# Fourier mixer of a two-layer diffusion backbone: three pairs of banks for the channel products, copies placed around the norm, second token block by channel groups

## The chip, the cores and the metric

The kernel runs as one program on the 8 cores of one Trainium2 chip. Each core computes 1024 tokens with the whole set of weights: cores 0 and 4 take one sample each, the other six share the 16 prompts (four blocks of 256 tokens per core, some of them empty). No core talks to another. The metric is the device time of the slowest core in microseconds (us); the median of three runs of the kernel before is 1312.28 us (1312.13 to 1312.91).

## What is computed

Two layers, each with a half-step SwiGLU FFN, a mixer and a second half-step FFN. Every one of these takes a normalised and modulated input. The mixer of the second layer, where the change lies, is the real part of a 2-D DFT over positions and over the 256 channels of each of four groups, and then a linear map:

```
def fourier_mix(h, w_out):
    bsz, t, _ = h.shape
    hg = h.astype(jnp.float32).reshape(bsz, t, FOURIER_GROUPS, D_MODEL // FOURIER_GROUPS)
    f = jnp.fft.fft2(hg, axes=(1, 3), norm='ortho').real
    return f.reshape(bsz, t, D_MODEL).astype(h.dtype) @ w_out

hh = modulate(rms_norm(x, g[1]), mod[:, 3], mod[:, 4])
x = x + mod[:, 5][:, None, :] * fourier_mix(hh, w_out_c)
```

## The kernel before, in words

Activations lie transposed: X is [channel in 128s, token], float32, in two blocks of 512 tokens (t = 0, 1); H holds the modulated input of the next product in bf16. The FFNs are `ffn(0)` to `ffn(3)`; `ffn(2)` stands just ahead of this mixer and `ffn(3)` behind it. Each engine runs one long program in a fixed, hand-written order, and semaphores tie them together: TensorE (PE) makes the products, VectorE (DVE) and ScalarE (ACT) share the copies out of PSUM and the norms, GpSimd (POOL) issues the weight loads into RING, four slots of 1 MB, and SyncE (SP) issues the loads that need no cast, among them the two DFT tables.

PSUM is used as eight banks PS[0..7] of 512 float32 columns, or as four pairs PP[0..3]; PP[2] is PS[4] and PS[5], which the down products of an FFN use in turn.

`mixer1` is the mixer of the second layer. Its stages on PE:

- `channel(n)`, n = 0 to 15, one for each of 8 token tiles of 128 (tt) and each of 2 pairs of groups (gp): four matmuls of 258 columns with the channel table CS1, into a pair of banks. A copy to AB (kept in HID) follows. Here gp = 0 uses PP[0] and DVE copies it, gp = 1 uses PP[1] and ACT copies it, so `channel(n)` waits for the copy of `channel(n - 2)`. s_fm counts the products, s_fcd and s_fca the copies of DVE and ACT.
- Products 0 to 7 need only the first block of 512 tokens, whose norm was finished inside `ffn(2)`. Products 8 to 15 need the norm of the second block: the squares and their sum over channels (`square`, `added`), one matmul with ones that adds over partitions (`ss_added`, line 419, between products 1 and 2), the root on ACT (`rsqrt`), then eight pieces of `normed` on DVE into three buffers TMP and of `hmod` on ACT into H. Copies and pieces alternate on both engines.
- Between products 7 and 8 stand three `ada` steps (ADA_FOU): 32 matmuls of one column each with a slab of modulation weights. Each step waits for the small addition (MOD) that DVE makes for the one before. When PE is done with such a slab, POOL may load the next thing into its slot: the second half of the output weights after the first step, and the first two slabs of `ffn(3)` after the others.
- `middle(tb)` (line 765) and `position(tb, g)` (line 758): the products with the tables CT and STt over all 1024 positions. They come after a wait for both tables (s_ft) and for all 16 copies. The tables are issued by SP when the last down product of `ffn(2)` is done, as they lie over its weights.
- `out_proj(1)` ends the mixer.

Of the kernel before, what the change touches and what calls it, by code (L numbers as in the profile page):

```python
# [9 lines left out]
AF = mybir.ActivationFunctionType  # L10
# [94 lines left out]
ADA_PS = {(0, 11): 4, (0, 14): 5}  # L105

ROOTS_AT = {3: 0, J_END[1] + 3: 4}

NORMS_AT = {3: 2, 7: 3, 32: 6, 37: 7}

# [59 lines left out]
def build():  # L170
# [33 lines left out]
    H = sb("H", [128, 8, T], BF16)  # L204
# [61 lines left out]
    AB = view(hid, 0, [8, 4, 288], BF16)  # L266
# [104 lines left out]
    def pe_program(e):  # L371
# [94 lines left out]
        def out_block(l, t, d):  # L466

            o = l * 16 + t * 8 + d
            filled(("out", l, d // 4))
            if l == 1 and d == 0:  # L470
                q.wait_ge(s_fcd, 8 + 8 * (t + 1))
                q.wait_ge(s_fmid, 4 * (t + 1))
                q.wait_ge(s_xup, 48)
            if l == 0 and d == 0:
                q.wait_ge(s_aob, 14 + 2 * t)
                q.wait_ge(s_yb, 4)
            if l == 0 and t == 0:
                if d >= 4:
                    q.wait_ge(s_ox, d - 3)
            else:  # L480
                q.wait_ge(s_ox, o - 1)
            w = slab(("out", l, d // 4))
            for k in range(8):
                ins = e.matmul(PS[OUT_PS[o]], w[:, k, (d % 4) * 128:(d % 4) * 128 + 128], mixed_rows(l, k, t),  # L484
                               start=k == 0, stop=k == 7)
            ins.then_inc(s_om, 1)
# [253 lines left out]

        def channel(n):

            tt, gp = n // 2, n % 2
            if n >= 2:
                q.wait_ge(s_fca if gp else s_fcd, n // 2)
            for g in range(2):
                for cc in range(2):
                    ins = e.matmul(PS[2 * gp + g][:, 0:258], H[:, 4 * gp + 2 * g + cc, tt * 128:(tt + 1) * 128],
                                   CS1[:, 2 * gp + g, cc, :], start=cc == 0, stop=cc == 1)
            ins.then_inc(s_fm, 1)  # L750

        def position(tb, g):

            i = tb * 4 + g
            q.wait_ge(s_fcd, 8 + 2 * (i - 1) if i >= 2 else 8)
            for part, tab in enumerate((CT, STt)):
                for tt in range(8):
                    ins = e.matmul(PP[i % 2][:, tk(part)], AB[:, tt, g, part * 128:(part + 1) * 128], tab[:, tt, tk(tb)],  # L758
                                   start=tt == 0, stop=tt == 7)
            ins.then_inc(s_fm, 1)  # L760
# [7 lines left out]
        def mixer1():  # L768
            b1 = NORM[1, 1] + 1
            q.wait_ge(s_h, 8 * b1)  # L770
            q.wait_ge(s_cs, 16)
            for n in range(8):
                channel(n)
                if n == 1:
                    ss_added(b1)
            q.wait_ge(s_rs, 2 * b1 + 1)
            for ls in ADA_FOU:
                ada(*ls)
            q.wait_ge(s_h, 8 * (b1 + 1))
            for n in range(8, 16):  # L780
                channel(n)
            q.wait_ge(s_ft, 32)
            q.wait_ge(s_fcd, 8)
            q.wait_ge(s_fca, 8)
            q.wait_ge(s_adad, ADA_N[ADA_FOU[-1]] + 1)
            for tb in range(2):
                middle(tb)
                for g in range(4):
                    position(tb, g)
            out_proj(1)  # L790
# [21 lines left out]
    def act_program(e):  # L812
        q = Eng(e)

        def act(out, in_, func, bias=None, scale=None):
            kw = {}
            if bias is not None:
                kw["bias"] = bias
            if scale is not None:
                kw["scale"] = scale  # L820
            return e.activation(out=out, in_=in_, func=func, **kw)  # L821

        def square(b, c, sem_x, value):
            q.wait_ge(sem_x, value)
            if b in ADDED:
                q.wait_ge(s_ss, SS_END[b] if b % 2 == 0 else SS_END[b - 1])
                q.wait_ge(s_sqa, 7 * ADDED.index(b) + (0 if c < 2 else max(1, c - 2)))
                act(SQF[c % 2], X[:, b % 2, c, :], AF.Square).then_inc(s_sq, 1)
                return
            if b > 0:  # L830
                q.wait_ge(s_ss, SS_END[b] if b - 1 in ADDED else SS_END[b - 1] + c + 1)
            act(SQ[:, c, :], X[:, b % 2, c, :], AF.Square).then_inc(s_sq, 1)

        def rsqrt(b):
            q.wait_ge(s_ss, SS_END[b + 1])
            q.wait_ge(s_tm, 8 * (b - 1))
            act(RS[b % 2], PS[6 + b % 2], AF.Ln, bias=EPSC, scale=1.0 / D).then_inc(s_rs, 1)
            q.wait_ge(s_rs, 2 * b + 1)
            act(RS[b % 2], RS[b % 2], AF.Exp, scale=-0.5).then_inc(s_rs, 1)
# [15 lines left out]
        def ffn(fi):  # L855
            l, sub = fi // 2, (fi % 2) * 2
            p0 = fi * NP
            n = 0
            if fi == 0:
                for p in range(4):  # L860
                    silu(p)
                for c in range(4):
                    square(1, c, s_x[1], 16)
                silu(4)
                for c in range(4, 8):
                    square(1, c, s_x[1], 16)
                n = 5
            rsqrt(NORM[l, sub] + 1)
            silu(p0 + n)
            hmod(l, sub, 1, 0, 3)  # L870
            silu(p0 + n + 1)
            hmod(l, sub, 1, 3, 6)
            silu(p0 + n + 2)
            hmod(l, sub, 1, 6, 8)
            for p in range(n + 3, NP):
                silu(p0 + p)
            if fi == 3:
                return
            nl, nsub = ((0, 1), (1, 0), (1, 1))[fi]
            nb = NORM[nl, nsub]  # L880
            for d in range(8):
                square(nb, d, s_xup, fi * 16 + d + 1)
            square(nb + 1, 0, s_xup, fi * 16 + 9)
            rsqrt(nb)
            q.wait_ge(s_um, (fi + 1) * NP)
            for d in range(1, 8):
                square(nb + 1, d, s_xup, fi * 16 + 9 + d)
                if d in (1, 2):
                    hmod(nl, nsub, 0, 4 * (d - 1), 4 * d)
# [114 lines left out]
            out_proj(0)  # L1004

        def channel(n):
            q.wait_ge(s_fm, n + 1)
            q.wait_ge(s_dn, 48)
            act(AB[:, n // 2, 2:4, 0:258], PP[1][:].rearrange("p (g n) -> p g n", g=2)[:, :, 0:258], AF.Identity).then_inc(s_fca, 1)

        def position(tb, g):
            i = 4 * tb + g
            q.wait_ge(s_fm, 16 + 5 * tb + g + 2)
            q.wait_ge(s_fcd, 8 + 2 * (i - 1))
            act(ODD[i % 2], PP[i % 2][:, 512:1024], AF.Identity).then_inc(s_odd, 1)

        def middle(tb):
            for g in range(4):
                q.wait_ge(s_fcd, 8 + 8 * tb + 2 * g + 2)
                act(H[32 * g:32 * g + 1, 4 + g, tk(tb)], PS[6 + tb][32 * g:32 * g + 1, :], AF.Identity).then_inc(s_fmid, 1)  # L1020

        def mixer1():
            rsqrt(NORM[1, 1] + 1)
            for i in range(4):
                channel(2 * i + 1)
                hmod(1, 1, 1, 2 * i, 2 * i + 2)
            for n in range(9, 16, 2):
                channel(n)
            for tb in range(2):
                for g in range(4):  # L1030
                    position(tb, g)
                middle(tb)
            out_proj(1)
# [20 lines left out]
    def dve_program(e):  # L1054
# [406 lines left out]
        def mixer1():  # L1461
            b1 = NORM[1, 1] + 1
            q.wait_ge(s_dn, 48)
            for i in range(4):
                channel(2 * i)
                normed(b1, 2 * i, 2 * i + 2)
            for ls in ADA_FOU:
                ada(*ls)
            for n in range(8, 16, 2):
                channel(n)  # L1470
            q.wait_ge(s_fm, 16)
            for tb in range(2):
                for g in range(4):
                    q.wait_ge(s_odd, 4 * tb + g + 1)
                    even, odd = PP[g % 2][:, 0:512], ODD[g % 2]
                    tt_(H[:, g, tk(tb)], even, odd, ALU.add).then_inc(s_fcd, 1)
                    tt_(H[:, 4 + g, tk(tb)], even, odd, ALU.subtract).then_inc(s_fcd, 1)
            out_proj(1)

        def channel(n):  # L1480
            q.wait_ge(s_fm, n + 1)
            e.tensor_copy(out=AB[:, n // 2, 0:2, 0:258], in_=PP[0][:].rearrange("p (g n) -> p g n", g=2)[:, :, 0:258]).then_inc(s_fcd, 1)

        setup()
        ada(*ADA_PRO[0])
# [367 lines left out]
```

## Time and profile before

The profiled execution took 1313.49 us; the span of its slowest core, core 5, is 1311.9 us.

| quantity of core 5 | value |
|---|---|
| span, first to last instruction | 1311.9 us |
| PE busy | 1213.6 us (93%) |
| DVE busy | 557.7 us (43%) |
| ACT busy | 418.4 us (32%) |
| POOL busy | 118.4 us (9%) |
| share of PE in the chain that ended last | 81% |
| share of DMA in that chain | 7% |
| largest lines of that chain | L381 (gate and up products) 44%, L455 (down products) 23% |

The page gives busy times of the engines over the whole span. The stage of this change is some 22 us of it, so it is read from the timelines of the engines, the granted clock and the DMA queues in that stretch. In these, a row groups instructions of one form that follow each other, and what stands in brackets is how long the engine was idle before and who released it.

### The profile page before, as it was taken

What the parts mean: (1) busy time and instruction counts of PE and PEld (TensorE: products, weight loads), DVE (VectorE), ACT (ScalarE), POOL (GpSimd) and SP (SyncE); (2) the same over time, 40 slices, a digit from 0 to 9 for tenths busy, and PEclk for the clock granted to TensorE, in tenths of its full rate; (3) what the DMA queues carried; (4) which work ended last, traced back from release to release, by engine and by line L of the source; (5) the groups of instructions that cost most, each with busy time, mean ns of one, the idle gap of its engine ahead of it and who ended that gap; (6) DMA issues with size and microseconds to landing.
All of it is one profiled execution on the core that took longest, in us unless ns stands there. A gap on an engine that the chain in (4) does not pass through costs nothing.

```text
span 1311.9 us, 17481 instructions; the slowest of 8 cores (1297.9 to 1311.9 us)
## 1 busy us (share of the span) xinstructions
PE 1213.6 (93%) x6414; PEld 562.0 (43%) x6414; DVE 557.7 (43%) x840; ACT 418.4 (32%) x598; POOL 118.4 (9%) x170
## 2 busy tenths in 40 slices
PE   1699999999786689999899999999997999999999
PEld 1244444444342344444344444444444544444444
DVE  1133422345985755355536443445644253422111
ACT  3351111237775875411111341111134254111100
POOL 1001000012251010001100001100000000010000
PEclk8699999999897889999989999999998999999999
DMA  9969966314425277589981058897315335983011
GB/s 179 202 114 161 172 115 115 74 17 101 109 41 94 52 133 144 84 144 149 170 151 33 0 97 151 156 167 153 65 32 165 61 64 92 164 143 68 17 56 57
DMA packets 27938, 139.75 MB, mean 107 GB/s; under 512 B 5072, under 2 KB 5328, under 8 KB 15952
## 3 DMA queue, kind: packets, MB, share of 16 engines
q0 software_dynamic: 22096, 121.12, 53.9%
q1 hardware_dynamic: 5760, 17.52, 3.9%
q8 instruction: 53, 0.87, 0.3%
q14 instruction: 29, 0.24, 0.1%
HBM read 251.33 MB, written 8.40 MB: 198 GB/s over the span
## 4 chain that ended last, share of the span: by engine, by line
PE 81%; DMA 7%; ACT 4%; DVE 3%; issue 3%; POOL 0%; DVEq 0%; ACTq 0%; POOLq 0%
PE pp L381 44%; PE pp L455 23%; DMA RING<-wgu 5%; PE pp L484 4%; DMA RING<-wada 2%; PE pp L758 2%; ACT SCR L821 2%; PE pp L645 1%; PE pp L622 1%; PE pp L554 1%; PE pp L533 1%; PE pp L508 1%; PE pp L628 1%; PE pp L391 1%; ACT HID L821 1%
## 5 line engine op out<-in xcount | busy, mean ns | idle before, releaser
L381 PE MATMUL pp<-H,RING 128*128 128x512 bf16 x2880 | 639.9, 384 | 13.2 <-DMA RING<-wgu 11.5
L381 PEld LDWEIGHTS pp<-H,RING 128*128 128x128 bf16 x2880 | 283.2, 99 | 361.0 <-issue 44.6
L821 ACT ACTIVATE SCR<-pp 128x512 f32<-128x512 f32 (+1 forms) x226 | 150.6, 668 | 522.3 <-PE pp L381 475.3
L455 PE MATMUL pp<-HID,WD 128*128 128x512 bf16 x1408 | 306.3, 379 | 0.0
L1058 DVE TENSOR_TENSOR HID<-SCR,pp 128x512 bf16<-128x512 f32 x176 | 121.0, 688 | 363.6 <-PE pp L381 363.3
L455 PEld LDWEIGHTS pp<-HID,WD 128*128 128x128 bf16 x1408 | 137.1, 98 | 164.3
L1061 DVE SCALAR_TENSOR_TENSOR X<-pp,COEF,X 128x512 f32<-128x512 f32 x96 | 71.9, 751 | 216.5 <-PE pp L455 191.5
L821 ACT ACTIVATE SCR<-X 128x512 bf16<-128x512 f32 (+1 forms) x96 | 58.8, 625 | 218.1 <-DVE X L1061 188.1
L1061 DVE SCALAR_TENSOR_TENSOR SCR<-RING,SCF,SCR 128x512 f32<-128x512 bf16 x133 | 99.6, 749 | 8.7 <-DVE SCR L1061 0.5
L821 ACT ACTIVATE H<-SCR,MOD,COEF 128x512 bf16<-128x512 f32 x96 | 71.7, 805 | 21.8 <-DVE MOD L1058 15.4
L1058 DVE TENSOR_TENSOR SCR<-X,SCR 128x512 f32<-128x512 f32 x96 | 62.2, 686 | 20.9 <-ACT SCR L821 19.3
L1517 POOL DMA_DIRECT2D RING<-wgu x44 | 23.5, 534 | 393.4 <-PE pp L381 255.5
L391 PE MATMUL pp<-SC,RING 128*128 128x1 bf16 x544 | 16.2, 164 | 37.1 <-DMA RING<-wada 33.6
L1517 POOL DMA_DIRECT2D RING<-wada x36 | 19.7, 549 | 312.3 <-PE pp L381 229.5
L622 PE MATMUL pp<-RING,SB 128*128 128x256 bf16 (+1 forms) x160 | 25.1, 290 | 23.5 <-DVE HID L1343 12.2
L1058 DVE TENSOR_TENSOR SCR<-SCR 128x512 f32<-128x512 f32 (+1 forms) x61 | 41.9, 686 | 4.8 <-ACT SCR L821 2.5
L484 PE MATMUL pp<-H,RING 128*128 128x512 bf16 x160 | 39.7, 381 | 0.0
L645 PE MATMUL pp<-SCR,HID 128*128 128x256 bf16 (+1 forms) x224 | 34.2, 282 | 0.3 <-DVE HID L1058 0.3
L1527 POOL DMA_DIRECT2D WD<-wdn x44 | 23.5, 538 | 114.3 <-PE pp L455 76.1
L391 PEld LDWEIGHTS pp<-SC,RING 128*128 128x128 bf16 x544 | 16.0, 98 | 40.1 <-issue 38.5
L821 ACT ACT_TABLE_LOAD x22 | 28.2, 1283 | 14.4 <-PE pp L411 4.3
L554 PE MATMUL pp<-H,RING 128*128 128x512 bf16 x128 | 32.2, 391 | 0.1
(108 smaller groups left out, 649.4 us busy)
## 6 DMA issues: line engine op xcount, KB each, us to landing
RING<-wgu POOLq DMA_DIRECT2D x44, 1024.0 KB, 13.3
RING<-wada POOLq DMA_DIRECT2D x36, 1024.0 KB, 10.4
WD<-wdn POOLq DMA_DIRECT2D x44, 512.0 KB, 16.0
RING<-win POOLq DMA_DIRECT2D x5, 1024.0 KB, 9.2
X<-xin SPq DMA_DIRECT2D x2, 2048.0 KB, 15.8
RING<-wout POOLq DMA_DIRECT2D x4, 1024.0 KB, 9.9
yout<-X SPq DMA_DIRECT2D x16, 256.0 KB, 2.0
RING<-btab POOLq DMA_DIRECT2D x4, 896.0 KB, 8.6
```

Of the source, the lines that this page charges most:

```text
L381: ins = e.matmul(out, wv[:, k, cols], H[:, k, tk(t)], start=k == 0, stop=k == 7)
L391: ins = e.matmul(PS[ADA_PS.get((l, s), 7)][:, cc:cc + 1], w[:, k, cc * 128:(cc + 1) * 128], SC[:, k:k + 1], start=k == 0, stop=k == 7)
L455: ins = e.matmul(PS[4 + g % 2], WD[:, f, d * 128:(d + 1) * 128], HID[:, f, tk(t)], start=f == 0, stop=f == NF - 1)
L484: ins = e.matmul(PS[OUT_PS[o]], w[:, k, (d % 4) * 128:(d % 4) * 128 + 128], mixed_rows(l, k, t), start=k == 0, stop=k == 7)
L554: ins = e.matmul(PS[QK_PP[u] * 2 + half], w[:, k, c0:c0 + 128], H[:, k, tk(t)], start=k == 0, stop=k == 7)
L622: e.matmul(S[:, h, a, cols], SB2[:, own, :], tb[:, h, var, e0 + cols.start:e0 + cols.stop], start=a == 0 and i == 0, stop=False)
L645: ins = e.matmul(PS[4 + ci % 2][:, h * 256 + cols.start:h * 256 + cols.stop], Vz[:, jt, j, h * 64:h * 64 + 128], EB[n % 3][:, h, a, cols], ...
L758: ins = e.matmul(PP[i % 2][:, tk(part)], AB[:, tt, g, part * 128:(part + 1) * 128], tab[:, tt, tk(tb)], start=tt == 0, stop=tt == 7)
L821: return e.activation(out=out, in_=in_, func=func, **kw)
L1058: return e.tensor_tensor(out=out, in0=in0, in1=in1, op=op)
L1061: return e.scalar_tensor_tensor(out=out, in0=in0, scalar=scalar, in1=in1, op0=op0, op1=op1)
L1517: e.dma_start(out=dst, in_=src).then_inc(s_ring[s], 16)
```

## The change

The channel products take three pairs of banks in turn (PP[n % 3]) in place of two, so `channel(n)` waits for the copy of `channel(n - 3)`. Who copies is no longer set by the group pair but by two lists, CH_ACT (7 products) and CH_DVE (9 products). ACT copies product 0 ahead of its last square in `ffn(2)`, products 1 and 2 ahead of the root, 6 and 7 between the root and the eight pieces of `hmod`, which now stand in one run; DVE copies 3, 4 and 5 ahead of its eight pieces of `normed`. The matmul with ones moves behind product 4. For the second token block the products go by group pair, gp = 0 for the four token tiles and then gp = 1, and each waits only for the half of the norm that it reads. The counts that later stages wait for follow the lists.

```diff
+CH = [(tt, gp) for tt in range(4) for gp in range(2)] + [(tt, gp) for gp in range(2) for tt in range(4, 8)]
+CH_ACT = (0, 1, 2, 6, 7, 12, 14)
+CH_DVE = (3, 4, 5, 8, 9, 10, 11, 13, 15)
+NFA, NFD = len(CH_ACT), len(CH_DVE)
...
         def channel(n):
 
-            tt, gp = n // 2, n % 2
-            if n >= 2:
-                q.wait_ge(s_fca if gp else s_fcd, n // 2)
+            tt, gp = CH[n]
+            if n in (2, 5):
+                q.wait_ge(s_xup, 48)
+            if n >= 3:
+                if n - 3 in CH_ACT:
+                    q.wait_ge(s_fca, CH_ACT.index(n - 3) + 1)
+                else:
+                    q.wait_ge(s_fcd, CH_DVE.index(n - 3) + 1)
+            if n >= 8:
+                q.wait_ge(s_h, 8 * (NORM[1, 1] + 1) + 4 * gp + 4)
             for g in range(2):
                 for cc in range(2):
-                    ins = e.matmul(PS[2 * gp + g][:, 0:258], H[:, 4 * gp + 2 * g + cc, tt * 128:(tt + 1) * 128],
+                    ins = e.matmul(PS[2 * (n % 3) + g][:, 0:258], H[:, 4 * gp + 2 * g + cc, tt * 128:(tt + 1) * 128],
...
             for n in range(8):
                 channel(n)
-                if n == 1:
+                if n == 4:
                     ss_added(b1)
             q.wait_ge(s_rs, 2 * b1 + 1)
             for ls in ADA_FOU:
                 ada(*ls)
-            q.wait_ge(s_h, 8 * (b1 + 1))
             for n in range(8, 16):
                 channel(n)
             q.wait_ge(s_ft, 32)
-            q.wait_ge(s_fcd, 8)
-            q.wait_ge(s_fca, 8)
+            q.wait_ge(s_fcd, NFD)
+            q.wait_ge(s_fca, NFA)
...
+                if fi == 2 and d == 7:
+                    channel(0)
                 square(nb + 1, d, s_xup, fi * 16 + 9 + d)
...
         def mixer1():
+            channel(1)
+            channel(2)
             rsqrt(NORM[1, 1] + 1)
-            for i in range(4):
-                channel(2 * i + 1)
-                hmod(1, 1, 1, 2 * i, 2 * i + 2)
-            for n in range(9, 16, 2):
-                channel(n)
+            channel(6)
+            channel(7)
+            hmod(1, 1, 1, 0, 8)
+            channel(12)
+            channel(14)
...
             q.wait_ge(s_dn, 48)
-            for i in range(4):
-                channel(2 * i)
-                normed(b1, 2 * i, 2 * i + 2)
+            for n in (3, 4, 5):
+                channel(n)
+            normed(b1, 0, 8)
             for ls in ADA_FOU:
                 ada(*ls)
-            for n in range(8, 16, 2):
+            for n in CH_DVE[3:]:
                 channel(n)
```

## Rows read from the trace of the kernel before

**Rows 1.** Spans of the cores: span, mean granted clock of TensorE.
```profile
core 5: 1311.9 us, clock 0.965
core 6: 1307.2 us, clock 0.969
```

**Rows 2.** Timeline of PE, core 5: start, length (us), line, operands, count [idle before].
```profile
995.01 1.06 PE L748 MATMUL pp<-SCR,H 128*128 128x258 bf16 x8
997.89 0.38 PE L419 MATMUL pp<-SCR,ONESB 128*128 128x512 bf16 x1 [1.82 <-DVE SCR L1058]
...
1005.63 0.98 PE L391 MATMUL pp<-SC,RING 128*128 128x1 bf16 x32
1007.20 0.94 PE L391 MATMUL pp<-SC,RING 128*128 128x1 bf16 x32 [0.58 <-DVE MOD L1058]
...
1009.37 3.59 PE L748 MATMUL pp<-SCR,H 128*128 128x258 bf16 x16
...
1014.87 1.06 PE L748 MATMUL pp<-SCR,H 128*128 128x258 bf16 x8 [0.45 <-DVE HID L1482]
1016.87 2.03 PE L765 MATMUL pp<-WD,HID 128*97 128x512 bf16 x8 [0.95 <-ACT HID L821]
```

**Rows 3.** Timeline of ACT, core 5: last square, root, copies (HID), pieces of hmod (H).
```profile
996.18 0.63 ACT L821 ACTIVATE SCR<-X 128x512 f32<-128x512 f32 x1 [4.12 <-DVE X L1061]
998.37 0.69 ACT L821 ACTIVATE SCR<-pp,SM 128x512 f32<-128x512 f32 x1 [1.55 <-PE pp L419]
...
1000.73 1.52 ACT L821 ACTIVATE H<-SCR,MOD,COEF 128x512 bf16<-128x512 f32 x2 [0.47 <-DVE SCR L1058]
1002.16 0.58 ACT L821 ACTIVATE HID<-pp 128x516 bf16<-128x516 f32 x1
1002.64 1.50 ACT L821 ACTIVATE H<-SCR,MOD,COEF 128x512 bf16<-128x512 f32 x2
```

**Rows 4.** Timeline of DVE, core 5: last sum, a copy, two pieces of normed, MOD.
```profile
997.05 0.69 DVE L1058 TENSOR_TENSOR SCR<-SCR 128x512 bf16<-128x512 f32 x1 [0.42 <-ACT SCR L821]
997.66 0.69 DVE L1482 CAST HID<-pp 128x516 bf16<-128x516 f32 x1
999.95 1.29 DVE L1058 TENSOR_TENSOR SCR<-X,SCR 128x512 f32<-128x512 f32 x2 [1.59 <-ACT SCR L821]
...
1006.90 0.15 DVE L1058 TENSOR_TENSOR MOD<-pp,PAR 128x4 f32<-128x4 f32 x1
```

**Rows 5.** Stretches of 1 us, core 5: busy by engine, PEclk (granted clock), DMA share, GB/s.
```profile
1009.00:1010.00 1.00, 1.00 (x24) 0.80 (x21) 0.16 (x1) 0.00 (x0) 0.21 (x1) 0.57 0.64 82
...
1012.00:1013.00 1.00, 0.96 (x6) 0.49 (x4) 0.54 (x1) 0.00 (x0) 0.00 (x0) 0.72 0.88 156
```

**Rows 6.** Timeline of PE on core 7: products 8 to 15.
```profile
1002.07 7.27 PE L748 MATMUL pp<-SCR,H 128*128 128x258 bf16 x32
```

**Rows 7.** Granted clock on core 7 in one stretch, columns as in Rows 5.
```profile
1007.70:1008.70 1.00, 0.82 (x5) 0.33 (x4) 0.13 (x1) 0.60 (x1) 0.00 (x0) 0.82 0.95 147
```

**Rows 8.** Issues: second table and output weights (KB, us to landing), timelines of SP, POOL.
```profile
WD<-stab SPq DMA_DIRECT2D x1, 2048.0 KB, 13.7
995.64 0.42 SPq L1641 DMA_DIRECT2D WD<-stab  x1
1007.16 0.53 POOL L1517 DMA_DIRECT2D RING<-wout  x1 [55.84 <-PE pp L391]
```

**Rows 9.** DMA queues, core 5, from 1002 to 1008 us: packets, MB, share of 16 engines.
```profile
q1 hardware_dynamic: 164, 2.42, 101.8%
```

**Rows 10.** The same view from 50 to 58 us: the load of X beside weight loads.
```profile
q1 hardware_dynamic: 84, 1.38, 53.3%
q0 software_dynamic: 90, 0.66, 47.0%
```

**Rows 11.** Issue of that load of X, and the queues from 46 to 48 us.
```profile
43.84 0.33 SPq L1623 DMA_DIRECT2D X<-xin  x1
...
q0 software_dynamic: 41, 0.34, 105.0%
```

More of the change, by code:

```diff
@@ L470, in out_block @@
             if l == 1 and d == 0:
-                q.wait_ge(s_fcd, 8 + 8 * (t + 1))
+                q.wait_ge(s_fcd, NFD + 8 * (t + 1))
                 q.wait_ge(s_fmid, 4 * (t + 1))
@@ L754, in position @@
             i = tb * 4 + g
-            q.wait_ge(s_fcd, 8 + 2 * (i - 1) if i >= 2 else 8)
+            q.wait_ge(s_fcd, NFD + 2 * (i - 1) if i >= 2 else NFD)
             for part, tab in enumerate((CT, STt)):
@@ L1006, in channel @@
         def channel(n):
+            tt, gp = CH[n]
             q.wait_ge(s_fm, n + 1)
             q.wait_ge(s_dn, 48)
-            act(AB[:, n // 2, 2:4, 0:258], PP[1][:].rearrange("p (g n) -> p g n", g=2)[:, :, 0:258], AF.Identity).then_inc(s_fca, 1)
+            act(AB[:, tt, 2 * gp:2 * gp + 2, 0:258], PP[n % 3][:].rearrange("p (g n) -> p g n", g=2)[:, :, 0:258],
+                AF.Identity).then_inc(s_fca, 1)
         def position(tb, g):
@@ L1013, in position @@
             q.wait_ge(s_fm, 16 + 5 * tb + g + 2)
-            q.wait_ge(s_fcd, 8 + 2 * (i - 1))
+            q.wait_ge(s_fcd, NFD + 2 * (i - 1))
             act(ODD[i % 2], PP[i % 2][:, 512:1024], AF.Identity).then_inc(s_odd, 1)
@@ L1018, in middle @@
             for g in range(4):
-                q.wait_ge(s_fcd, 8 + 8 * tb + 2 * g + 2)
+                q.wait_ge(s_fcd, NFD + 8 * tb + 2 * g + 2)
                 act(H[32 * g:32 * g + 1, 4 + g, tk(tb)], PS[6 + tb][32 * g:32 * g + 1, :], AF.Identity).then_inc(s_fmid, 1)
         def mixer1():
+            channel(1)
+            channel(2)
             rsqrt(NORM[1, 1] + 1)
-            for i in range(4):
-                channel(2 * i + 1)
-                hmod(1, 1, 1, 2 * i, 2 * i + 2)
-            for n in range(9, 16, 2):
-                channel(n)
+            channel(6)
[3 more added lines that the diff above has]
+            channel(14)
             for tb in range(2):
@@ L1480, in channel @@
         def channel(n):
+            tt, gp = CH[n]
             q.wait_ge(s_fm, n + 1)
-            e.tensor_copy(out=AB[:, n // 2, 0:2, 0:258], in_=PP[0][:].rearrange("p (g n) -> p g n", g=2)[:, :, 0:258]).then_inc(s_fcd, 1)
+            e.tensor_copy(out=AB[:, tt, 2 * gp:2 * gp + 2, 0:258],
+                          in_=PP[n % 3][:].rearrange("p (g n) -> p g n", g=2)[:, :, 0:258]).then_inc(s_fcd, 1)
         setup()
```

## The prediction, as it was written before the changed kernel ran

> **What bounds the kernel now.** I read the spans of the cores first: core 5 is the slowest by 4.7 us [rows 1], so the time is that of core 5, and what another core wins counts nothing. On its page TensorE (PE) is busy 93% of the span and makes 81% of the chain that ended last. In the stage of this change that is different, and the timelines show it. From the first channel product to the first product with the tables 21.86 us pass (995.01 to 1016.87) [rows 2]. The 64 matmuls, the three ada steps and the sum with ones are not enough work for that. The reader should see three parts in the chain: (a) from 995.0 the norm of the second block (last square, last sum, sum with ones, root) [rows 2 to 4]; (b) to 1007, eight pieces of norm, alternating with copies on both engines, and behind them on DVE the small addition MOD at 1006.90, for which the second ada step waits [rows 2, 4]; (c) from 1009.37, products 8 to 15, which wait for copies and for a slow clock [rows 2, 5]. Everything after 1016.87 is dense PE work and should move as a block, and so should the loads that it releases.
>
> The profiled execution took 1313.49 us around a span of 1311.9; the median of the runs is 1312.28, so it stands 1.21 above the median. I sum against the profiled execution and take the saving off the median.
>
> **Part a: start of the norm.** Product 0 ends at about 995.6 (995.01, three spacings of 0.11, one matmul of 0.27), so ACT copies it from 995.7. Copies are 0.48 from start to start of the next instruction (1002.16 to 1002.64) [rows 3], so the square can start at 996.18, which is when it starts now. Cost zero to 0.1. Product 2 waits for the last update of X, which releases that same square, and so starts at about 996.15; product 3 waits for copy 0 (free at 996.4). Product 4 waits for copy 1, which ACT makes behind the square (996.75 to 997.35), so PE starts it at 997.5 and has issued it at 997.95. The sum with ones stands behind it now; it started at 997.89 [rows 2] and will at 997.95 to 998.05. So the new place costs about 0.1. ACT's copy 2 fits into its present idle 1.55 us ahead of the root [rows 3]. DVE has 997.66 to 999.95 for copies 3, 4 and 5, at 0.6 each from start to start (997.05 to 997.66) [rows 4]; product 5 is done at 998.7, so copy 5 ends at about 999.6, ahead of the root. Covered, with 0.4 to spare. If it did not fit, each tenth would go to the norm. Nothing is won here.
>
> **Part b: norm and ada.** Products 6 and 7 wait for copies 3 and 4 on DVE and end at about 999.7. ACT copies them from 999.8 to 1000.8, while DVE makes its first piece (now 999.95 to 1000.65); the first piece of hmod starts at 1000.73 [rows 3] and then at 1000.85. Eight pieces in one run are 0.71 apart (1000.73 to 1002.16 for two). Now four of the eight 0.48-us copies lie among them, three of them ahead of the last pair. The last piece of DVE waits for a free TMP, so for five pieces of ACT: 1000.85 + 4 x 0.71 + 0.8 = 1004.5. It ends at 1005.2. The first ada step has no such wait: it stands behind product 7 and runs from 999.7 to 1000.7, where it now runs at 1005.63. So DVE's MOD comes at 1005.2 in place of 1006.90: **minus 1.7**. From MOD to product 8 are two ada steps, 2.47 us now (1006.90 to 1009.37) [rows 2, 4], and they stay: product 8 starts at 1007.7. The norm is done before that, so the split of its wait by group pairs hides nothing and costs nothing. Bounds: minus 1.2 if the copies around the root delay the norm by 0.5, minus 1.9 if not at all.
>
> **Part c: products 8 to 15.** Now 7.50 us from the first to the table products (1009.37 to 1016.87) [rows 2]. The last 0.95 is the wait for the last copy. Two terms decide. With copies the limit, DVE has six of the eight; 0.6 each gives 4.8 us for eight products. With the clock at its low level (1.2 GHz, granted 0.5), a matmul takes about 0.22 from start to start (sixteen in 3.59 us), so a product takes 0.88, longer than a copy, and a third pair of banks wins nothing. On core 5 the granted clock fell at 1009.1 and rose at 1012.6 (0.57 and 0.72 in those two stretches) [rows 5], 3.2 us after product 8 started; on core 7 it rose 6.0 us after (0.82 in the stretch from 1007.7, product 8 at 1002.07) [rows 6, 7]. PE will be emptier ahead of product 8 than now, with nothing between 1000.7 and 1005.5, so I take a low clock at its start, for the mean of these two, 4.6 us: 5.2 products. The other 2.8 go at 0.6: 1.7 us. Then 1.2 for the end of the last matmul, the copy and the waits on both sides. Sum 7.5, so **no saving** in part c; table products could start at 1015.2. With 3.2 us low: 3.6 products, 4.4 x 0.6 = 2.6, sum 7.0 (1014.7). With 6.0: 7.9 (1015.6). With no low clock 6.0 (1013.7).
>
> The Trainium skill (TensorE: Matmul & The Clock Gate, "A second HAM failure mode: psum-queue depth-cycling") says that short idle times between groups of matmuls, from cycling through PSUM, make the clock swing between its two levels. By it, a third pair of banks could leave PE at full clock. The rows disagree in part: the clock on core 5 is down in dense work too.
>
> **What is moved past: the loads.** Each ada step that PE finishes gives up a slot, and POOL then issues the next load. The second half of the output weights is issued at 1007.16 [rows 8], 0.5 after the first ada step. It will be at about 1001.2. But the tables are then in flight: the second was issued at 995.64 and landed 13.7 later, at 1009.34 [rows 8], and the table products wait for it. Now the two hardly meet. I price the meeting from the only long overlap of the kinds of queue: beside weight loads the SP queue moved 1.38 MB in 8 us, 0.17 MB per us, with 53% of the engines [rows 10]; alone it moves 2.42 MB in 6 us, 0.40 [rows 9]. The small writes at the end take 1.3 us (data mostly done at 1008, landing 1009.34). If the weights start 1.1 us after their issue (1002.3), 2.4 MB of tables are left: at 0.17 they land at 1017.5, at 53% of 0.40 at 1015.0. A newcomer to busy engines may start later: X, issued at 43.84, moved nothing up to 48 [rows 11]. With 3.2 us of lag, 1.5 MB are left at 1004.4: landing 1012.8 to 1014.5. So tables land between 1012.8 and 1017.5, and the middle, about 1015, is just when the copies are done. The two weight loads of ffn(3) are issued 0.7 to 1.7 earlier and queue behind; they are not needed for 50 us.
>
> The Trainium skill (DMA: Bandwidth & Descriptors, "Queues, rings and completion order") says that each DMA engine takes turns between its queues, a packet at a time. The 84 and 90 packets side by side [rows 10] agree; it speaks against moving the ada step ahead of the tables' landing.
>
> **Sum.** Part a +0.1 (inside part b's 1000.85), part b -1.7, part c 0, tables 0 to +2.3, taken at +0.1: table products at 1015.3 in place of 1016.87, **-1.6 us**. Profiled 1311.9; median **1310.7**.
>
> **Rivals.** (1) *The clock stays high in part c.* For it: PE has products almost without a gap from 995 to 999.7. Against: in front of product 8 it has only one-column matmuls. Then copies are ready at 1013.7, but the tables must have landed too; with an early landing of 1013 the table products start at 1013.8, -3.1 us: 1309.2. (2) *The tables land late.* The output weights take half of the engines at once and the tables move at 0.17: 1017.5 and 0.15 of waiting, +0.8. The point from which it costs is a landing after 1015.2, and after 1016.7 the kernel is slower than before. PE would then be idle for over 2 us, and after an idle time of 1.82 us [rows 2] its clock went down to half on this core; a low level that lasts 3.4 us, as from 1009.1 to 1012.6 [rows 5], would lose 1.7 of table products. Together +2.5: 1314.8; without the clock +0.8: 1313.1. (3) *It doesn't do what it says.* Copies 3 to 5 push the norm back by 0.5 to 1 and the clock is low for 6 us: -0.6: 1311.7, which lies with the forecast.
>
> **How the numbers follow.** Forecast with (3): 0.62, own range 1310.0 to 1312.0. Rival (1) 0.18. Rival (2) 0.20, half of it with the clock. The range for 8 in 10 reaches from 1308.9 to 1313.6. A measurement can tell about 0.2% (2.6 us) from no change. Faster by more than that (below 1309.7): most of (1), 0.17. Slower by more (above 1314.9): 0.08 of (2). The rest, 0.75, is within 0.2%.
>
> **What would show it.** Part a: the sum with ones within 0.2 us of 2.9 after the first channel product. Part b: first ada step 4.7 after it, the second at 10.5, product 8 at 12.7 (now 14.4). Part c: 7 to 8 us from product 8 to the table products, DVE's copy the releaser. Rival 2: the releaser is the DMA of the tables, and their landing is more than 15 us after the issue. Rival 1: the granted clock is 1.0 over products 8 to 15. I am wrong if core 5 isn't the slowest any more, or if the rest doesn't move as a block.

## The result, and the profile after

Changed against before, the ratio of the times is **1.0021, 95% interval 1.0014 to 1.0027**: the change costs about 2.7 us of 1313. Medians of 32 runs each are 1315.73 us (changed) and 1313.21 us (before). The forecast was a gain of 1.6 us and a median of 1310.7. The sign was wrong. Of 33 executions of the changed kernel 5 fell into a slower state of the chip, in which one die or both show a lower clock, and the ratio leaves such executions out; in the other 28 core 5 is the slowest in 11, core 4 in 10, core 6 in 6 and core 7 in 1.

The profiled execution of the changed kernel took 1313.65 us, with a span of 1312.1 us. The page shows next to nothing of it, except one new line in the chain that ended last: the DFT sine table (WD<-stab), with 2%.

```profile
span 1312.1 us, 17367 instructions; the slowest of 8 cores (1299.1 to 1312.1 us)
...
PE pp L386 44%; PE pp L460 23%; DMA RING<-wgu 5%; PE pp L489 4%; DMA RING<-wada 2%; PE pp L770 2%; ACT SCR L832 2%; DMA WD<-stab 2%; PE pp L627 1%; PE pp L650 1%; PE pp L559 1%; PE pp L633 1%; PE pp L538 1%; PE pp L513 1%; ACT L832 1%
```

The spans of the cores, changed kernel (span, mean granted clock). In this execution core 4 is the slowest; core 5 was in [rows 1].

```profile
core 1: 1299.1 us, clock 0.982
...
core 3: 1311.6 us, clock 0.967
core 4: 1312.1 us, clock 0.977
core 5: 1304.3 us, clock 0.968
```

The timeline of PE on core 4 answers to [rows 2]. L760 are the channel products, L424 the sum with ones, L396 the ada steps, L777 the first table products. Columns as there.

```profile
991.80 2.22 PE L760 MATMUL pp<-SCR,H 128*128 128x258 bf16 x16
994.32 0.61 PE L760 MATMUL pp<-SCR,H 128*128 128x258 bf16 x4 [0.29 <-ACT HID L832]
994.77 0.38 PE L424 MATMUL pp<-SCR,ONESB 128*128 128x512 bf16 x1
994.98 1.60 PE L760 MATMUL pp<-SCR,H 128*128 128x258 bf16 x12
996.41 0.94 PE L396 MATMUL pp<-SC,RING 128*128 128x1 bf16 x32
1002.25 0.99 PE L396 MATMUL pp<-SC,RING 128*128 128x1 bf16 x32 [4.90 <-DVE MOD L1075]
1003.66 0.99 PE L396 MATMUL pp<-SC,RING 128*128 128x1 bf16 x32 [0.41 <-DVE MOD L1075]
1004.51 5.61 PE L760 MATMUL pp<-SCR,H 128*128 128x258 bf16 x32
1014.95 3.66 PE L777 MATMUL pp<-WD,HID 128*97 128x512 bf16 x8 [4.84 <-DMA WD<-stab]
```

Count from the first channel product. Sum with ones at 2.97 us (2.88 before), first ada step at 4.61 (10.62), second at 10.45 (12.19), product 8 at 12.71 (14.36). The last copy is done at 19.1 (1010.92 on DVE). So the work on the engines gained what it should, and more. Then PE stands 4.84 us and is released by the sine table; the table products start at 23.15 in place of 21.86. And the eight matmuls of `middle(0)` take 3.66 us in place of the 2.03 of [rows 2].

DVE on core 4, the last of its eight pieces of normed, MOD, and the last copy:

```profile
996.82 5.22 DVE L1075 TENSOR_TENSOR SCR<-X,SCR 128x512 f32<-128x512 f32 x8 [0.40 <-ACT SCR L832]
1001.95 0.15 DVE L1075 TENSOR_TENSOR MOD<-pp,PAR 128x4 f32<-128x4 f32 x1
...
1010.22 0.70 DVE L1500 CAST HID<-pp 128x516 bf16<-128x516 f32 x1 [0.32 <-PE pp L760]
```

The granted clock on core 4 in stretches of 1 us (columns as in [rows 5]): it rises in the stretch from 1008, within products 8 to 15, is still 1.00 while PE stands, and is at its lower level, 1.2 GHz, from the moment that the table products start.

```profile
1008.00:1009.00 1.00, 1.00 (x9) 0.68 (x7) 0.75 (x2) 0.25 (x1) 0.00 (x0) 0.91 0.95 205
...
1012.00:1013.00 1.00, 0.00 (x0) 0.00 (x0) 0.00 (x0) 0.00 (x0) 0.00 (x0) 1.00 0.97 172
...
1015.00:1016.00 1.00, 1.00 (x3) 0.71 (x4) 0.00 (x0) 0.00 (x0) 0.00 (x0) 0.51 1.08 164
1016.00:1017.00 1.00, 1.00 (x4) 0.69 (x3) 0.00 (x0) 0.00 (x0) 0.00 (x0) 0.50 1.00 164
1017.00:1018.00 1.00, 1.00 (x3) 0.58 (x3) 0.00 (x0) 0.00 (x0) 0.00 (x0) 0.50 1.00 164
1018.00:1019.00 1.00, 0.95 (x4) 0.44 (x4) 0.00 (x0) 0.00 (x0) 0.00 (x0) 0.79 0.97 156
```

Now the loads, which answer to [rows 8 to 10]. Issues on core 4 (KB, us to landing), with the issue times from the timelines of SP and POOL:

```profile
WD<-ctab SPq DMA_DIRECT2D x1, 2048.0 KB, 9.9
WD<-stab SPq DMA_DIRECT2D x1, 2048.0 KB, 22.1
RING<-wout POOLq DMA_DIRECT2D x1, 1024.0 KB, 17.6
...
992.43 0.42 SPq L1660 DMA_DIRECT2D WD<-stab  x1
...
997.89 0.53 POOL L1536 DMA_DIRECT2D RING<-wout  x1 [49.79 <-PE pp L396]
```

And the two queues on core 4 between 1004 and 1010 us: the SP queue (q1) moves 1.00 MB in 6 us with half of the engines, where it moved 2.42 MB in as long [rows 9]. The first line below is the SP queue alone, in the 8 us from 994 to 1002.

```profile
q1 hardware_dynamic: 172, 2.56, 100.1%
```
```profile
q1 hardware_dynamic: 61, 1.00, 49.9%
q0 software_dynamic: 55, 0.45, 48.8%
```

All cores of the profiled execution, worked out from the same rows of each. "Stage" is from the first channel product to the table products, "to out_proj" from the first channel product to the first product of `out_proj(1)`.

| core | starts at | stage | sine table lands, after issue | PE waits for | middle(0) | to out_proj |
|---|---|---|---|---|---|---|
| 0 | 990.43 | 22.65 | 21.6 | table, 4.51 | 3.63 | 55.5 |
| 1 | 984.50 | 19.48 | 16.1 | copy, 1.16 | 2.03 | 50.7 |
| 2 | 987.77 | 19.92 | 18.8 | table, 1.60 | 2.03 | 51.1 |
| 3 | 990.67 | 23.23 | 22.2 | table, 4.06 | 3.71 | 57.1 |
| 4 | 991.80 | 23.15 | 22.1 | table, 4.84 | 3.66 | 56.0 |
| 5 | 988.50 | 19.88 | 17.1 | copy, 1.16 | 2.03 | 51.1 |
| 6 | 989.46 | 22.74 | 21.7 | table, 3.48 | 3.71 | 56.9 |
| 7 | 983.94 | 20.16 | 16.5 | copy, 1.16 | 2.03 | 51.4 |

Before, core 5 needed 53.1 us to `out_proj` and the others up to 53.8, and every core's stage was 21.86 to 22.61. Each core compared with itself, four cores gained 2.0 to 2.9 us to `out_proj` and four lost 2.1 to 3.5. In each of the pairs (0, 1), (2, 3), (4, 5), (6, 7) it is the core that comes later that loses, and the time is that of a late core.

### The profile page after: what moved, and what is told of

Read it like the earlier page. It is cut to its first block, busy times and chain, and to the rows that moved or that the text cites. A ratio compares the mean times of both kernels' runs of the same rounds, so it can differ in the third digit from the quotient of the medians.

```text
span 1312.1 us, 17367 instructions; the slowest of 8 cores (1299.1 to 1312.1 us)
## 1 busy us (share of the span) xinstructions
PE 1202.2 (92%) x6301; PEld 561.1 (43%) x6414; DVE 558.4 (43%) x841; ACT 417.5 (32%) x597; POOL 118.6 (9%) x170
## 4 chain that ended last, share of the span: by engine, by line
PE 80%; DMA 9%; ACT 4%; DVE 3%; issue 3%; POOL 0%; DVEq 0%; ACTq 0%; SPq 0%; POOLq 0%
PE pp L386 44%; PE pp L460 23%; DMA RING<-wgu 5%; PE pp L489 4%; DMA RING<-wada 2%; PE pp L770 2%; ACT SCR L832 2%; DMA WD<-stab 2%; PE pp L627 1%; PE pp L650 1%; PE pp L559 1%; PE pp L633 1%; PE pp L538 1%; PE pp L513 1%; ACT L832 1%
## 5 line engine op out<-in xcount | busy, mean ns | idle before, releaser
L386 PE MATMUL pp<-H,RING 128*128 128x512 bf16 x2821 | 634.2, 384 | 19.1 <-DMA RING<-wgu 8.8
L396 PE MATMUL pp<-SC,RING 128*128 128x1 bf16 x544 | 16.3, 164 | 40.4 <-DMA RING<-wada 32.5
L396 PEld LDWEIGHTS pp<-SC,RING 128*128 128x128 bf16 x544 | 16.0, 99 | 43.4 <-issue 41.9
```

What stands on the lines that cost most here:

```text
L386: ins = e.matmul(out, wv[:, k, cols], H[:, k, tk(t)], start=k == 0, stop=k == 7)
L396: ins = e.matmul(PS[ADA_PS.get((l, s), 7)][:, cc:cc + 1], w[:, k, cc * 128:(cc + 1) * 128], SC[:, k:k + 1], start=k == 0, stop=k == 7)
```

## The experiments

Theory Q: the early ada step frees a slot early, the 1 MB of weights then takes half of the DMA engines from the tables, and PE waits for the sine table. Rival H: the table is late for another reason, such as the neighbour's reading. Rival P: the loss lies behind the table products. All ratios are to the kernel before, on the same chip: e1 to e4 on one, e5 to e8 on a second, e9 and e10 on a third.

| run | ratio, 95% interval | stage, 8 cores | sine table, after issue |
|---|---|---|---|
| changed kernel | 1.0021, 1.0014 to 1.0027 | 19.5 to 23.2 | 16.1 to 22.2 |
| e1_hold | 0.9970, 0.9959 to 0.9981 | 19.3 to 20.4 | 12.7 to 17.0 |
| e2_split | 0.9977, 0.9966 to 0.9987 | 19.2 to 20.4 | 16.8 to 22.1 |
| e3_ada_later | 0.9981, 0.9971 to 0.9990 | 19.9 to 21.1 | 12.2 to 17.7 |
| e4_early_in_before | 1.0003, 0.9993 to 1.0014 | 22.2 to 22.5 | 13.0 to 20.5 |
| e5_hold_depth2 | 0.9992, 0.9981 to 1.0003 | 20.6 to 20.8 | 12.2 to 15.4 |
| e6_hold_split | 0.9972, 0.9963 to 0.9982 | 19.3 to 19.5 | 12.7 to 17.0 |
| e7_mods | 0.9944, 0.9927 to 0.9961 | 15.6 to 16.7 | 13.2 to 17.0 |
| e8_whole_norm | 0.9982, 0.9972 to 0.9991 | 18.5 to 19.1 | 13.1 to 17.3 |
| e9_mods_no_hold | 0.9985, 0.9973 to 0.9997 | 15.6 to 16.7 | 15.7 to 22.6 |
| e10_mods_no_split | 0.9957, 0.9944 to 0.9970 | 15.7 to 18.0 | 13.4 to 16.9 |

**e1_hold**: on the changed kernel, one wait.

```diff
         for use in FOU_LOADS:
+            if use == ("out", 1, 1):
+                q.wait_ge(s_ft, 32)
             load(use)
```

> The changed kernel, but POOL issues the second half of the output weights only when both tables have landed. Theory Q (the early ada step frees a slot, and the 1 MB of weights then takes half of the DMA engines from the tables): the second table lands 13 to 17 us after its issue on every core (17 to 22 in the changed kernel), the table products no longer wait for it on the slowest core (4.84 us in the changed kernel) but for the last copy, the stage from first channel product to table products is 19.5 to 20.2 us in place of 23.2, and the kernel is 0.2% faster than before (ratio 0.998, 2 to 3 us) where the changed one is 0.2% slower. Rival H (the second table is late because a neighbouring core reads memory at the same time, or for any reason other than this core's own weights): it still lands after 20 us and more, and the time stays at that of the changed kernel, ratio 1.002.

The table lands 12.7 to 17.0 us after its issue, no core waits for it, and the gain is a little larger than theory Q had it (0.9970 where 0.998 stood). So the weights are what makes the table late enough to cost, and rival H falls as a cause of the loss. But the wait holds them on all eight cores, so this run doesn't separate a core's own weights from its partner's; that its own take half of the engines is read from the packets above. What the pair does stays: the later core of each pair still lands later here (14.3 to 17.0 us against 12.7 to 13.8). The weights add 6.5 us on the later cores and 3.8 on the earlier ones (means of four). PE on core 1, the slowest of that run, whose table had the latest landing of the eight: the table products are released by the copy, and the clock is high.

```profile
999.32 5.48 PE L760 MATMUL pp<-SCR,H 128*128 128x258 bf16 x32
1005.96 2.02 PE L777 MATMUL pp<-WD,HID 128*97 128x512 bf16 x8 [1.16 <-DVE HID L1500]
...
1004.78 0.53 POOL L1536 DMA_DIRECT2D RING<-wout  x1 [61.87 <-DMA WD<-stab]
```

One wait on POOL turns the loss of 0.2% into a gain of 0.3%.

**e2_split**: on the changed kernel, the weights as early as there; the sine table has a semaphore of its own, s_ft2.

```diff
-            q.wait_ge(s_ft, 32)
+            q.wait_ge(s_ft, 16)
...
             for part, tab in enumerate((CT, STt)):
+                if part == 1:
+                    q.wait_ge(s_ft2, 16)
```

> The changed kernel with the weights as early as there, but the table products wait for the cosine table alone, and for the sine table only ahead of the first product that reads it, 3.5 us later (16 matmuls at full clock). Theory Q with its clock term: the sine table still lands 20 to 22 us after its issue on the late cores, PE loses only what is left of the 4.84 us after 3.5 (0 to 2 us), and with the idle time shorter the eight matmuls of the first middle take 2.0 us in place of 3.66. Time 3 to 5 us below the changed kernel, ratio to before 0.998 to 0.999. Rival P (the loss lies not in the wait at the table products but in what comes behind it): ratio stays at 1.002.

The sine table is as late as in the changed kernel (21.6 to 22.1 us on four cores) and the time is that of e1_hold within the intervals; `middle(0)` takes 2.03 us on all cores. So the whole loss is the wait and the clock behind it, and rival P falls.

**e3_ada_later**: on the changed kernel.

```diff
             q.wait_ge(s_rs, 2 * b1 + 1)
+            q.wait_ge(s_h, 8 * b1 + 5)
             for ls in ADA_FOU:
```

> The changed kernel, but PE makes the first ada step only after the fifth piece of hmod of the second block, some 4 us later than in the changed kernel and still ahead of the DVE addition that the chain waits for, so nothing else moves. A dose between the changed kernel and e1: the weights are issued 10 to 10.5 us after the first channel product in place of 6. Theory Q: the second table lands 14 to 17 us after its issue, the wait at the table products is gone or under 1 us on the slowest core, stage 19.5 to 20.5 us, ratio 0.998 to 0.999. Rival H: no change against the changed kernel, 1.002.

The table lands 12 to 18 us after its issue and no core waits for it. The step came at 9.69 us and the weights at 11.2 (10 to 10.5 expected), a little too late to hide: product 8 starts at 13.36 in place of 12.71, so "nothing else moves" was wrong by 0.65 us. The ratio fits.

**e4_early_in_before**: on the kernel before, the early step alone.

```diff
+                if n == 3:
+                    q.wait_ge(s_rs, 2 * b1 + 1)
+                    ada(*ADA_FOU[0])
...
-            for ls in ADA_FOU:
+            for ls in ADA_FOU[1:]:
```

> The kernel before, with one thing of the change alone: the first ada step stands behind channel product 3 (with its wait for the root), not behind product 7, so the weights are issued some 4 us earlier; banks, copies and the order of the norm are as before. Theory Q: the second table lands 17 to 21 us after its issue (12 to 16 before), on the later cores it becomes the last wait of the table products, which start up to 1 us later than before, and the kernel is no faster than before, ratio 1.000 to 1.002. Rival H (the tables would be as late without this): landing stays at 12 to 16 us, table products wait for the last copy, ratio 0.999 to 1.000.

The landing moves as theory Q says: 19.1 to 20.5 us on cores 0, 2, 4 and 7, where 12.1 to 16.0 was the span of all eight before. That the table would be the last wait was wrong: the table products still wait for ACT's copy on all eight cores, at 22.2 to 22.5, and the ratio is 1. The late table costs only once the copies are done ahead of it. Here is core 7 of that run:

```profile
997.40 0.98 PE L391 MATMUL pp<-SC,RING 128*128 128x1 bf16 x32
...
1014.05 2.03 PE L765 MATMUL pp<-WD,HID 128*97 128x512 bf16 x8 [0.95 <-ACT HID L823]
```

**e5_hold_depth2**: on e1_hold, the wait of products 8 to 15 for the copy two back.

```diff
-            if n >= 3:
-                if n - 3 in CH_ACT:
+            if n >= 3:
+                k = n - 3 if n < 8 else n - 2
+                if k in CH_ACT:
```

> e1_hold with products 8 to 15 waiting for the copy two products back in place of three (same banks), so that only the depth of the third pair is taken away there. If the third pair is what shortened part c (first product 8 to table products, 6.6 to 7.7 us in e1_hold, 7.5 to 8.2 in the kernel before): part c goes back to 7.3 to 8.2 us and the time rises by about 0.7 us, ratio to before 0.9975. If the shorter part c has another cause (the clock, or who copies): it stays at 6.6 to 7.7 and the ratio at 0.997.

Part c (12.72 to the table products) is 7.9 to 8.1 us in place of 6.5 to 7.7. The mean stage of the eight cores is 20.76 us against 19.77 in e1_hold and 19.43 in e6_hold_split (same chip), so the third pair is worth 1.0 to 1.3 us there. The ratio missed: 0.9992 in place of 0.9975. It fits the rows, though: 51.9 to 52.1 us to `out_proj` are some 1.6 us less than before, or 0.9988. PE waits twice for DVE now (core 6):

```profile
1005.08 3.83 PE L761 MATMUL pp<-SCR,H 128*128 128x258 bf16 x16
1009.12 2.06 PE L761 MATMUL pp<-SCR,H 128*128 128x258 bf16 x12 [0.21 <-DVE HID L1501]
1011.41 0.61 PE L761 MATMUL pp<-SCR,H 128*128 128x258 bf16 x4 [0.23 <-DVE HID L1501]
1013.18 2.02 PE L778 MATMUL pp<-WD,HID 128*97 128x512 bf16 x8 [1.16 <-DVE HID L1501]
```

**e6_hold_split**: both remedies, e1_hold with the split of e2_split (its diff is the sum of theirs).

> e1_hold with the table products of e2_split as well: weights held until both tables have landed, and the sine table waited for only where it is read. By theory Q the one makes the other idle: in e1_hold no core waits for a table any more, so the split adds nothing. Stage 19.3 to 20.4 us, ratio 0.997 like e1_hold within its interval. If a wait for the tables were hidden in e1_hold behind that for the last copy, the stage would fall below 19.

0.9972 against 0.9970: each remedy makes the other idle, as long as the copies are the last to arrive.

**e7_mods**: on e6_hold_split, DVE makes the additions MOD between its pieces of normed.

```diff
-            normed(b1, 0, 8)
-            for ls in ADA_FOU:
-                ada(*ls)
+            for i in range(4):
+                normed(b1, 2 * i, 2 * i + 2)
+                if i < 3:
+                    ada(*ADA_FOU[i])
```

> e6_hold_split with the additions MOD of the three ada steps between the pieces of normed on DVE (after 2, 4 and 6 pieces) in place of behind all eight. PE then need not idle 4.9 us between the first and the second ada step. Second ada step 6.6 us after the first channel product (10.46 now), third at 8.4 (11.86), product 8 at 9.4 (12.7), stage 16 to 17.5 us in place of 19.3 to 20.4, with the sine table needed at 20 and landed at 13 to 17. Time 3 us below e1_hold, ratio to before 0.9945. Against it: the copy of product 8 waits on DVE behind the last two pieces, and the clock may be low for longer; then the stage is 18 and the ratio 0.996.

This is the version with the lowest ratio, 0.9944 (1302.25 us against 1308.85 before on the same chip), and its interval lies below that of e6_hold_split. The 4.90 us of idle time between the first two ada steps is now 0.98, product 8 starts at 9.05 us, and the stage is 15.6 to 16.7 us against 22 before. PE on core 1:

```profile
995.75 0.94 PE L396 MATMUL pp<-SC,RING 128*128 128x1 bf16 x32
997.66 0.94 PE L396 MATMUL pp<-SC,RING 128*128 128x1 bf16 x32 [0.98 <-DVE MOD L1077]
999.24 0.94 PE L396 MATMUL pp<-SC,RING 128*128 128x1 bf16 x32 [0.64 <-DVE MOD L1077]
1000.18 5.48 PE L760 MATMUL pp<-SCR,H 128*128 128x258 bf16 x32
1006.83 2.03 PE L779 MATMUL pp<-WD,HID 128*97 128x512 bf16 x8 [1.16 <-DVE HID L1503]
```

**e8_whole_norm**: on e7_mods, products 8 to 15 wait for the whole norm.

```diff
+            q.wait_ge(s_h, 8 * (b1 + 1))
             for n in range(8, 16):
```

> e7_mods with the wait of products 8 to 15 for the whole norm of the second block, as before the change, in place of for the half that each reads. In the changed kernel the norm is finished before product 8 can start, so that the split by group pairs hides nothing; in e7_mods it is not. Product 8 at about 11.7 us (the eighth piece of hmod ends at 11.6) in place of 9.4, stage 18 to 19 us, 1.5 to 2 us more than e7_mods, ratio to before 0.996.

The stage came as expected (18.5 to 19.1): product 8 waits 2.93 us and is released by ACT's last piece (core 5).

```profile
1002.75 5.68 PE L760 MATMUL pp<-SCR,H 128*128 128x258 bf16 x32 [2.93 <-ACT H L835]
```

So the order by group pairs is worth 3 us of stage, but only once the ada steps no longer stand in its way. The ratio of 0.9982 is higher than the 0.996 expected. The stage is shorter than that of e1_hold (19.3 to 20.4), yet the ratio isn't lower; the intervals overlap by little (e1_hold up to 0.9981, e8_whole_norm from 0.9972), and no reason for a difference was sought.

**e9_mods_no_hold**: e7_mods without the hold.

```diff
-            if use == ("out", 1, 1):
-                q.wait_ge(s_ft, 16)
-                q.wait_ge(s_ft2, 16)
             load(use)
```

> e7_mods without the hold on the weights, which are then issued 6 us after the first channel product again, and the first two slabs of ffn(3) at 8 and 9.6 us (11.9 and 13.4 in the changed kernel) behind them. Theory Q: on the later core of each pair the sine table lands some 22 us after its issue, but it is needed at 15.7 + 3.5 = 19.2 us after the first channel product, so PE waits for it there for 2 to 4 us and then runs at the low clock for a while. Time 3 to 5 us above e7_mods, ratio to before 0.997 to 0.998. If the hold is worth nothing once the split is there: 0.9944 as e7_mods.

The four late cores wait 3.2 to 4.0 us for the sine table inside the first `position`, and of the gain of e7_mods some 5 us are lost, a little more than expected (0.9985 where 0.997 to 0.998 stood). Core 0 (L772 is `position`):

```profile
1008.92 1.89 PE L772 MATMUL pp<-WD,HID 128*128 128x512 bf16 x8
1014.09 13.66 PE L772 MATMUL pp<-WD,HID 128*128 128x512 bf16 x56 [3.29 <-DMA WD<-stab]
```

**e10_mods_no_split**: e7_mods with the hold, but the table products wait for both tables, as in the changed kernel.

> e7_mods without the split of the tables: the weights are held, and the table products wait for both tables. Both tables land 13 to 17.5 us after the first channel product in the runs with the hold (issue at 0.6), and the copies are done at 15.5, so PE waits 0 to 2.5 us for the sine table on the cores where it comes last, and none on the others. Stage 15.7 to 18, time 0.5 to 1.5 us above e7_mods, ratio to before 0.995 to 0.9955.

The table is last on four cores, by up to 2.4 us over the copies; where PE stood 3.60 us, `middle(0)` took 3.11 us (core 6, below). The ratio, 0.9957, is above that of e7_mods, but the intervals overlap, so the time doesn't show what the split is worth beside the hold.

```profile
1004.53 3.11 PE L777 MATMUL pp<-WD,HID 128*97 128x512 bf16 x8 [3.60 <-DMA WD<-stab]
```

## Why the prediction was wrong

**Part a** was right: the sum with ones at 2.97 us after the first channel product (2.9 to 3.0 worked out), copies 3 to 5 in one run ahead of normed.

**Part b** was right in mechanism and size: MOD 10.15 us after the start (10.2 worked out), product 8 at 12.71 (12.7), minus 1.65 us. That the split by group pairs hides nothing in this kernel was right too, and e8_whole_norm shows why: with the ada steps out of the way, the same split is worth 3 us.

**Part c** was mis-sized: 7.5 us and "no saving" stood there. On core 4 the last copy starts at 1010.22; the table products start 1.05 us behind that of the last copy in e1_hold, so here they could have started at 1011.27, 6.8 us after product 8. In e1_hold, where nothing else waits, part c took 6.5 to 7.7 against 7.5 to 8.2 before. The low clock was forecast well: on core 4 it lasted until 1008.2 (0.91 in the stretch from 1008), 3.7 us into part c, and over the eight cores 3.1 to 5.9, mean 4.5, where 4.6 stood. Too high was what remains beside it: for 3.2 us of low clock the forecast had 7.0 us, and cores 1 and 7 of e1_hold, with 3.2, took 6.6. e5_hold_depth2 shows that the third pair matters even so.

**The tables** are the step that failed. The prediction saw the mechanism, and named the point from which it costs, but let the tables land "between 1012.8 and 1017.5", 17.8 to 22.5 us after the start of the stage, and took "the middle, about 1015", "just when the copies are done": plus 0.1. On core 4 they landed 22.7 us after the start, past the upper end. So the term of +0.1 measured 3.7 us (23.15, where the copies would have let the table products start at 19.48), and 1.6 us of low clock behind the wait, which the sum didn't have.

The share was right: 49.9% of the engines, packets one to one with the weights. The Trainium skill (DMA: Bandwidth & Descriptors, "Queues, rings and completion order") has each engine take turns between its queues by packet; the 61 and 55 packets above agree. The lag of a newcomer was right too, weighed at 3.2 us and over 4 here. Even with it and the slower rate the forecast had 1014.5, 19.5 us after the start. Three sizes make up the rest. Alone the tables moved at 0.32 MB per us on core 4 (2.56 MB from 994 to 1002) where 0.40 stood [rows 9], so that 1.6 of the 4.2 MB were left 10.2 us after the start, where the forecast had 1.5 at 9.4. Beside the weights they moved at 0.17 (1.00 MB in 6 us), the lower of the two rates weighed. And the end, from the bulk of the data done (1012) to the landing (1014.5), took 2.5 us in place of 1.3.

**The sum** was made on core 5 alone, as the slowest by 4.7 us. It isn't always: the slowest core changes from execution to execution, and in the profiled one of the changed kernel core 4 and core 3 end last. Core 5 ends 7.6 us sooner than before there, but it had come to the stage 6.5 us sooner (988.50 in place of 995.01); only 2.0 of this is the change. What counts is what the change does to a late core of a pair.

**Rival 2** is what happened, with both of its terms: it had the landing at 1017.5 on core 5's scale (21.9 us after the issue), 2 us and more of idle time, and the clock. Its price with the clock, +2.5, is near what was measured (2.7), in part by luck. On core 4 the two terms are 23.15 - 21.86 = 1.3 us of later start (0.8 forecast) and 32.85 - 31.22 = 1.6 us from the table products to `out_proj` (1.7 forecast), together 2.9 against core 5 before and 2.3 against itself. On cores 3 and 6 the low clock lasted longer, and the second term is 2.6 and 2.9. It had a chance of 0.20 in the forecast, half of it with the clock. The gains of 1.65 us in part b and 0.7 in part c were real and bought only a longer wait: without the wait for the tables the changed kernel is 0.3% faster than before (e1_hold), with it 0.2% slower.

**Rival 1** did not happen as put: the clock was low (0.50) at product 8 on all eight cores. **Rival 3** did not either: MOD came at the time worked out, so the copies did not push the norm back. "The rest moves as a block" held but for the low clock behind the wait: from `out_proj` to the end core 5 took 263.8 us before, the four late cores 263.8 to 264.3.

## What to carry to other kernels

A step that is moved earlier takes along everything that it releases. Before moving it, list the loads that wait for it and what is in flight at their new time. If a needed transfer shares the engines with one that isn't needed for 50 us, one wait on the issuing queue is enough to put them in order, and a consumer of two tables should wait for each where it reads it. When a stage gains, read which wait is next in line on the worst core, not on the average one, and price it with the worst rate that the trace shows.

## What the runs showed of the hardware that I had not expected

**Pairs of cores.** In the changed kernel, in e2_split and in e9_mods_no_hold, in all 12 pairs (0, 1), (2, 3), (4, 5), (6, 7) it is the core that starts the stage later whose sine table lands late: 21.6 to 22.6 us after the issue, against 15.7 to 18.8 on its partner. In the kernel before the same order holds in all four pairs, by 1.3 to 2.2 us. From 996 to 998 us a packet of the tables on core 4 took 0.84 us (97.1% of 16 engines for 2 us, 37 packets), on core 5, which had begun 3.3 us sooner, 0.61 us between 991 and 993 (53 packets, 101.2%):

```profile
q1 hardware_dynamic: 37, 0.61, 97.1%
```
```profile
q1 hardware_dynamic: 53, 0.87, 101.2%
```

That the partner's own reading slows the later core fits this, but no run changed one core alone, so it is not shown. The Trainium skill (HBM Reference, "Specifications (TRN2)") says that two cores share one memory's bandwidth, and that a core reading alone gets more than one whose partner reads too; the direction agrees with these rows.

**The clock after a wait.** On cores 4 and 0 the granted clock was 1.00 through over 4 us of a standing PE and fell as the table products started; on cores 3 and 6 it fell while PE still stood, 1.4 and 0.7 us before. On core 3, PE starts again at 1013.90:

```profile
1012.00:1013.00 1.00, 0.00 (x0) 0.00 (x0) 0.00 (x0) 0.00 (x0) 0.00 (x0) 0.76 1.06 172
```

Waits of 3.48 to 4.84 us were followed by 3.63 to 3.71 us for `middle(0)`, one of 1.60 us and those of 1.16 us by 2.03; in e10_mods_no_split 3.60 us were followed by 3.11, 3.23 by 2.86 and 2.49 by 2.03. The forecast took its low level from an idle time of 1.82 us alone; idle times of 1.60 and 2.49 us were not followed by it here. The Trainium skill (TensorE: Matmul & The Clock Gate, "HAM oscillation — how this bites in real kernels") describes waits for DMA after which the next matmuls run at the lower clock; the four late cores agree.

**A newcomer's lag.** The weights were issued at 997.89 on core 4, and in the stretch from 998 to 1002 only the table queue moved anything; the first packets of the weights came after 1002, over 4 us after the issue. X in [rows 11] had moved nothing 4 us after its issue either. The lag helped the tables, and still they were late.
